# First dense branch: scores as three rounded passes, and the even transposes ahead of the scores

### Which function is being tuned?

```python
def _gqa_attend(q, k, v):
    b, n = q.shape[:2]
    qg = q.reshape(b, n, A_KV_HEADS, A_GROUP, HEAD_DIM)
    s = jnp.einsum('bqhgd,bkhd->bhgqk', qg, k).astype(jnp.float32) * (HEAD_DIM ** -0.5)
    p = jax.nn.softmax(s, axis=-1).astype(v.dtype)
    o = jnp.einsum('bhgqk,bkhd->bqhgd', p, v)
    return o.reshape(b, n, A_WIDTH)
```

### Which lines change?

In the projection, after the last placed unit, ACT rounds queries and keys of the first branch to a high part in four cuts of 896 columns (into the ring slot that the `kb` chunk has left), and DVE makes the low part in place in four cuts. The reload of that slot leaves SP's list in the projection and comes back in the next stage, behind a wait for all 32 scores of the branch. The scores of a unit are three rounded passes (high x high, low keys, low queries) over each piece of the keys, in turn for heads 0 and 1. The even transposes stand ahead of the scores in PE's list.

```diff
--- before.py
+++ after.py
@@ -1906,6 +1906,8 @@
     at = take("va", at, KT2, P)
     at = take("vb", at, KT2, BH * P)
     b["free"] = w[:, at:16384]
+    b["a_raw"] = w[:, 0:4 * S + 2 * KEYS]
+    b["a_high"], b["a_low"] = (k.arena_r[n][:, 0:4 * S + 2 * KEYS] for n in (FIRST["kb"] % NSLOT, NSLOT + 1))
@@ -1959,13 +1961,15 @@
+    a_cuts = [slice(n * 896, (n + 1) * 896) for n in range(4)]
+    a_high = len(split_order)
     def sync(sp):
         sp.wait_ge(out_product, ST)
         sp.dma_start(context, k.ctx_dram).then_inc(context_in, 16)
-        for c, after in (("qa", "qa"), ("kva", "qb"), ("qb", "vb"), ("kb", "kb"), ("vb", "vb")):
+        for c, after in (("qa", "qa"), ("kva", "qb"), ("qb", "vb"), ("vb", "vb")):
             sp.wait_ge(product, ends[after])
             k.load_chunk(sp, first + order.index(c) + NSLOT)
@@ -2045,6 +2049,11 @@
             if n < len(units):
                 unit(n)
+            if M < n <= M + len(a_cuts):
+                act.wait_ge(placed, ends["kva"])
+                act.wait_ge(product, ends["kb"])
+                cut = a_cuts[n - M - 1]
+                nc.scalar.activation(b["a_high"][:, cut], b["a_raw"][:, cut], ACT.Copy).then_inc(high, 1)
@@ -2120,6 +2129,10 @@
+        if not entry:
+            for n, cut in enumerate(a_cuts):
+                dve.wait_ge(high, a_high + n + 1)
+                V.tensor_tensor(b["a_low"][:, cut], b["a_raw"][:, cut], b["a_high"][:, cut].bitcast(F32), ALU.subtract)
@@ -2144,6 +2157,9 @@
+    queries, keys = ([x[:, lo:hi].rearrange("p (f s) -> p f s", f=f) for x in (b["a_high"], b["a_low"])]
+                     for lo, hi, f in ((0, 4 * S, 4), (4 * S, 4 * S + 2 * KEYS, 2)))
@@ -2160,21 +2176,22 @@
+        if 0 <= n - 2 < N:
+            turn(n - 2, 0)
         if n < N:
             i, g = units[n]
             for lo, hi in ((0, S), (S, KEYS)):
-                for e in range(2):
-                    if n >= 1 and lo == 0:
-                        pe.wait_ge(exped, 2 * (n - 1) + e + 1)
-                    rows = slice(HD * e, HD * (e + 1))
-                    j = nc.tensor.matmul(scores[e][:, lo:hi], b["qa"][rows, g, i * P:(i + 1) * P],
-                                         b["ka"][rows, g // 2, lo:hi], start=True, stop=True)
-                    if hi == KEYS:
-                        j.then_inc(score, 1)
+                for part, (q, c) in enumerate(((0, 0), (0, 1), (1, 0))):
+                    for e in range(2):
+                        if n >= 1 and lo == 0 and part == 0:
+                            pe.wait_ge(exped, 2 * (n - 1) + e + 1)
+                        rows = slice(HD * e, HD * (e + 1))
+                        j = nc.tensor.matmul(scores[e][:, lo:hi], queries[q][rows, g, i * P:(i + 1) * P],
+                                             keys[c][rows, g // 2, lo:hi], start=(part == 0), stop=(part == 2))
+                        if hi == KEYS and part == 2:
+                            j.then_inc(score, 1)
         if n < 2:
             keep_busy(k, 7, 4 - 2 * n)
-        if 0 <= n - 2 < N:
-            turn(n - 2, 0)
@@ -2575,6 +2592,8 @@
         def _(sp):
+            sp.wait_ge(a["score"], 2 * NA)
+            k.load_chunk(sp, FIRST["w_oa"])
             merge["sync"](sp)
             to["sync"](sp)
```

More of the change, by code:

```diff
@@ L2238, in gpsimd @@
                                         ALU.mult, ALU.mult).then_inc(scaled, 1)
-    return dict(N=N, tensor=tensor, vector=vector, scalar=scalar, gpsimd=gpsimd, exped=exped, turned=turned, placed_odd=placed_odd,
+    return dict(N=N, tensor=tensor, vector=vector, scalar=scalar, gpsimd=gpsimd, score=score, exped=exped, turned=turned, placed_odd=placed_odd,
                 product=product, kept=kept, scaled=scaled, inverse=inverse)
```

### Where does the old version spend its time?

How to read it: one execution, slowest core, us unless ns; L and a number is a source line. 1 busy time by engine, 2 the same in 40 slices (tenths; PEclk the granted TensorE clock), 3 DMA queues, 4 the chain that set the end, 5 groups by cost and what they waited for, 6 DMA issues and landing times.

```text
span 2934.6 us, 41345 instructions
## 1 busy us (share of the span) xinstructions
PE 2872.1 (98%) x14988; PEld 2304.5 (79%) x14988; DVE 2014.6 (69%) x2262; ACT 1602.4 (55%) x1749; POOL 543.9 (19%) x479
## 2 busy tenths in 40 slices
PE   8999999998999999999999899999999999999999
PEld 4688888765788888876788688888888888888887
DVE  8551234577622326836753699999999999999998
ACT  5242223336522324434632677777777777777775
POOL 1002100013112000003100232222232222222221
PEclk9899999998999999999999999999999999999999
DMA  8322322221132322110022799999999999999995
GB/s 349 149 101 93 122 87 86 90 74 44 38 121 87 119 97 93 58 72 1 1 86 87 259 403 386 386 386 386 386 386 386 386 386 378 386 386 380 381 383 220
DMA packets 88923, 638.87 MB, mean 218 GB/s; under 512 B 10448, under 2 KB 11664, under 8 KB 26096
## 3 DMA queue, kind: packets, MB, share of 16 engines
q1 hardware_dynamic: 78592, 599.97, 52.2%
q0 software_dynamic: 9936, 36.75, 4.7%
q10 hardware_dynamic: 288, 0.65, 0.1%
HBM read 611.28 MB, written 26.05 MB: 217 GB/s over the span
## 4 chain that ended last, share of the span: by engine, by line
PE 51%; DVE 3%; POOL 1%; issue 0%; ACT 0%; DMA 0%; SPq 0%; DVEq 0%; ACTq 0%
PE banks L263 15%; PE banks L265 15%; PE banks L264 15%; PE banks L2170 1%; PE banks L3346 1%; PE banks L3206 1%; PE banks L3328 1%; PE banks L2159 1%; DVE stat L2312 1%; PE banks L2186 1%; DVE arena_rounded L3225 1%; DVE arena L2325 0%; POOL arena L2366 0%; DMA arena_rounded<-bias_dram 0%; PE banks L3312 0%
## 5 line engine op out<-in xcount | busy, mean ns | idle before, releaser
L3225 DVE TENSOR_TENSOR arena_rounded<-arena,arena_rounded 128x2048 fp32r<-128x2048 f32 x420 | 950.6, 2285 | 89.4 <-ACT arena_rounded L3221 89.4
L3221 ACT ACTIVATE arena_rounded<-arena 128x2048 fp32r<-128x2048 f32 x420 | 801.5, 1918 | 207.8 <-PE banks L265 134.6
L263 PE MATMUL banks<-arena_rounded,operand_rounded 128*128 128x512 f32 (+1 forms) x2064 | 817.3, 396 | 2.7 <-DVE small_rounded L3517 1.3
L264 PE MATMUL banks<-arena_rounded,operand_rounded 128*128 128x512 f32 (+1 forms) x2064 | 801.7, 388 | 0.0
L265 PE MATMUL banks<-arena_rounded,operand_rounded 128*128 128x512 f32 (+1 forms) x1504 | 583.1, 388 | 0.0
L263 PEld LDWEIGHTS banks<-arena_rounded,operand_rounded 128*128 128x128 f32 x2064 | 387.9, 188 | 82.9 <-issue 3.5
L264 PEld LDWEIGHTS banks<-arena_rounded,operand_rounded 128*128 128x128 f32 x2064 | 388.2, 188 | 76.6 <-issue 1.0
L265 PEld LDWEIGHTS banks<-arena_rounded,operand_rounded 128*128 128x128 f32 x1504 | 282.5, 188 | 58.8
L264 PE MATMUL banks<-arena_rounded,arena_rounded 128*128 128x512 f32 (+1 forms) x688 | 266.0, 387 | 0.0
L263 PE MATMUL banks<-operand_rounded,arena_rounded 128*128 128x512 f32 (+2 forms) x712 | 265.8, 373 | 0.1
L265 PE MATMUL banks<-operand_rounded,arena_rounded 128*128 128x512 f32 (+2 forms) x712 | 263.5, 370 | 0.0
(11 more groups left out here) (519 smaller groups left out, 3874.0 us busy)
## 6 DMA issues: line engine op xcount, KB each, us to landing
arena<-in_gate SPq DMA_DIRECT2D x140, 1024.0 KB, 7.8
arena<-in_up SPq DMA_DIRECT2D x140, 1024.0 KB, 8.1
arena<-in_down SPq DMA_DIRECT2D x140, 1024.0 KB, 6.1
arena<-in_dense SPq DMA_DIRECT2D x62, 2048.0 KB, 7.6
arena<-in_dense SPq DMA_DIRECT2D x6, 1024.0 KB, 5.0
small<-in_rows SPq DMA_DIRECT2D x7, 512.0 KB, 7.5
resid<-in_x SPq DMA_DIRECT2D x4, 512.0 KB, 8.2
expert_sums<-operand SPq DMA_DIRECT2D x4, 512.0 KB, 4.0
```

The source lines that it names most:

```text
L263: nc.tensor.matmul(out, left[0], right[0], start=start, stop=False)
L264: nc.tensor.matmul(out, left[0], right[1], start=False, stop=False)
L3221: nc.scalar.activation(high[q % NHI], raw[:, q, :], ACT.Copy).then_inc(high_ready, 1)
L3225: nc.vector.tensor_tensor(low[q], raw[:, q, :], high[q % NHI].bitcast(F32), ALU.subtract).then_inc(low_ready, 1)
```

### What were the times without the change?

| | us |
|---|---|
| median of 3 runs | 2928.81 (2928.75 to 2931.53) |
| the profiled execution, its own time | 2936.49 |
| its span (first to last instruction) | 2934.6 |
| PE busy (matmuls) | 2872.1, 98% |
| weight loads busy | 2304.5, 79% |
| DVE, ACT, POOL busy | 2014.6, 1602.4, 543.9 |
| mean granted clock of TensorE | 0.99 of full speed |

### What happened to the run time?

Run time stayed within half a per cent, up by 0.22%.

The change takes 2934.46 us (median of 22 runs, 2930.08 to 2944.29), the kernel before 2928.74 (22 runs, 2927.03 to 2937.85). The ratio is 1.0022, with a 95% interval of 1.0015 to 1.003: 4.4 to 8.8 us slower. The median of the change lies 5.7 us above that of before, at the 5.9 us that I had set as the border of "no change", so the sign is known now and the size only roughly.

What follows compares the result with a forecast made beforehand. PE was taken to bound the steady unit (5.03 us), in a ring through ACT too. Terms +4.4, +0.6, -1.3, 0 and -0.4 gave +3.3 us: 2928.8 + 3.3 = 2932.1 us, own range 2929 to 2935, whole range 2927 to 2948.

Steps and rivals of the forecast that it cites:

- The wait in the new place: PE before the even transposes: idle 1.11 us in each of 13 rounds, until DVE has copied the odd ones.
- The size of the scores: PE time for a unit's scores in branch one: 1.24 us instead of 1.95, a gain of 0.71.
- a choice between two bounds: Rounded scores of a unit: 1.04 us if two row halves run at the same time (taken), 2.08 one after another.
- units 3 to 15: Steady part of branch one: twelve steps of 5.43 us, 65.2 instead of 60.73, +4.4 us.
- units 0 to 3: First rounds of branch one, set by latency: 13.41 instead of 12.78 us, +0.6.
- the end: From unit 15's scores to branch two's second: 8.80 instead of 10.06 us, -1.3, as the wait is gone.
- the border: Barrier at the projection's end: one of SP's three issues (1.28 us together) goes, -0.4 us.
- rounding: ACT and DVE cuts in the projection, at most 1.1 and 1.3 us each, hidden behind other work: 0.
- Each pass pays its load: Rival: every rounded score pass pays its weight load; scores 1.79, unit 5.98, about +12 us, 2941; chance 0.06.
- The heads one after another: Rival: rounded scores of both heads don't overlap; scores 2.28, unit 6.47, +19 us, 2948; chance 0.17.
- No wait: Rival: even transposes don't wait for DVE's copy, or it comes sooner; unit 4.32, some -10 us, 2918; chance 0.05.
- The clock: Rival: PE's clock falls with idle time and transposes; at half clock unit 9.8, +57 us, 2990; chance 0.02.

Runs made afterwards that it cites:

- e1: The changed kernel with the even transposes put back behind the scores, rounded passes kept; 2926.95 us, ratio 0.9987 to the kernel before.
- e2: The kernel before, fp32 scores kept, with only the even transposes moved ahead of the scores; 2942.48 us, ratio 1.0036.
- e6: The changed kernel with three banks for the transposes instead of two, one for the product, DVE's odd copy in two parts; 2917.05 us, ratio 0.9959.
- e4: The kernel before with the change's rounding cuts and moved load, scores still fp32, low part written to unread scratch; 2928.96 us, ratio 0.9997.
- e3: The changed kernel with each piece's three score passes listed for head 0, then for head 1, instead of in turn; 2941.01 us, ratio 1.002.
- e9: The three-bank kernel e6 with the even transposes back behind the scores; 2922.86 us in a single run.

### Why was the prediction right?

**The wait in the new place was the decisive step, and it holds.** Predicted was 1.11 us of idle time in each of 13 rounds, in front of the even transposes, released by DVE's copy. Measured: 1.14 in twelve of them, by the profile's count; the first, 2.0, belongs to the latency of the first rounds, which has its own term. On the prediction's own count (1.92 less 0.81 of work) it is 2.02 - 0.81 = 1.21. The step was 0.10 longer because I had taken 0.05 us from release to start, from an exp and a weight load, and it is 0.15 after this copy. The trace of before had a closer case that I did not use: there the transposes of the first round wait for ACT's copy, which ends at 1310.04, and they start at 1310.19.

```profile
1309.23 0.81 ACT L2222 ACTIVATE arena<-banks 128x768 f32<-128x768 f32 x1 [2.45 <-PE banks L2159]
1310.19 0.85 PE L2159 MATMUL banks<-const,arena 128*128 128x128 f32 x6 [0.99 <-ACT arena L2222]
```

e1, e2 and e6 confirm the cause from three sides.

**The size of the scores held, its make-up less so.** Predicted 1.24, measured 1.25. As row pairs of 0.23 and 0.12 us and one uncovered load (0.50 for the first pair against 0.39 for one record), the working was right. But I had written the whole 0.71 down as what rounded passes bring. e2 shows that 0.46 of it is the exp wait, which the move hides, and only 0.25 the passes; my own sentence of 1.49 us from head 1's weights on had the split in it. That the row halves of rounded matmuls overlap was a choice between two bounds, taken from fp32 work; no trace of before held such a matmul. For the sum the split of the 0.71 made no difference, for the question which part of the change to keep it is the main thing.

**The terms.** Predicted and measured against before: units 3 to 15 +4.4 and +5.3 (0.10 more of the late start and 0.01 of the scores, less 0.04 since the even transposes take 0.77 and not 0.81 up to the scores: 0.07, twelve times); units 0 to 3 +0.6 and +0.5; the end -1.3 and -1.2; the border -0.4 and -0.47; rounding 0 and 0. Together +3.3 and +4.2. The one term that was mis-sized is the release.

**What is left open.** The section explains +4.2 us; the medians differ by 5.7, and the interval is 4.4 to 8.8, so both the section's +4.2 and the forecast's +3.3 lie below it. Behind the section it takes 1488.6 us to the end in both traces, so the remaining 1.5 does not lie there. Ahead of it, where both kernels carry out the same code but for the hidden cuts, the execution of before took 7.1 us longer (1296.12 against 1288.99 to the last product): both hold stretches at half the clock (1.2 GHz), of other lengths in each (from 100 to 110 us the clock is 0.50 before and 0.96 in the change), so that part can't be compared to a microsecond. A pair with nearly the same time ahead is the change and e4 (1288.99 and 1289.14): they differ by 2933.56 - 2928.94 = 4.6 us in the time of the profiled executions, by 5.0 in their spans (2931.7 and 2926.7), and by 154.13 - 149.45 = 4.7 in the section. So no part of the change outside the section shows a cost. The rest may be the scatter of the medians; the runs don't settle it.

**The rivals.** *Each pass pays its load* would have made the scores 1.79 and the unit 5.98; they are 1.25 and 5.50. The rows of the weight loads show two pairs loaded while others run, in the same row halves:

```profile
1342.46 0.19 PEld L2189 LDWEIGHTS banks<-arena_rounded 64*128 64x128 f32 x2 [0.17 <-issue]
1342.57 0.42 PEld L2189 LDWEIGHTS banks<-arena_rounded,arena_rounded 64*128 64x128 f32 x4
```

The second passes' weights start to load at 1342.57, when the first passes (1342.46 to 1342.96) run in both row halves. This speaks against the rule of the Trainium skill (TensorE: Matmul & The Clock Gate, "The mechanism" of part 3) that a load overlaps running matmuls only where the row group differs. Only the first load of a unit is bare. *The heads one after another*: in the change the pairs start together, and even a list written head by head (e3) doesn't serialize them. *No wait*: the 13 waits refute it; e6 shows what no wait gives, 4.22 us a unit (I had worked out 4.32). *The clock*: 1.00 throughout, with PE idle for 13.7 of 66.05 us and transposes for 1.6 of each 5.5. The Trainium skill (same page, "Part 4: PE-mode transpose") remarks that a transpose doesn't count as busy in the same way; here the clock did not fall.

### What carries over to other kernels?

Before you move work ahead of something, look at what that something was covering: here the scores covered a copy that frees the banks of the moved transposes, and the idle time that appears is the copy's latency less the work left between. Here splitting the shared buffer took the wait away (4.22 us a unit), where another order only shortened it (4.97); with three banks the same move gains 7.9 us in the section (e9 to e6) where it loses 8.2 with two (e1 to the change). And test a change that has two parts one part at a time: here the rounded passes bring 0.25 us a unit in any place, and the move costs 0.72 or brings 0.56, depending on the banks.

### What was not expected of the hardware?

- **Matmuls of different row halves pass each other.** In e3 a list with three passes of head 0 and then three of head 1 ran pairwise and took 5.51 us a unit, like the list in turn (5.50). The Trainium skill (TensorE: Matmul & The Clock Gate, "The mechanism" of part 3) states that matmuls start in the list's order without reordering; the rows of e3 show otherwise for starts, and nothing was tested on ends. A matmul that waits for a semaphore did hold back those behind it (unit 1 of the change).
- **Rounded matmuls on 64 rows overlap completely.** Two of 512 columns in different row halves go in the 0.23 us of one on all 128 rows (two pairs from 1342.80 to 1343.26), and two of 256 in 0.12 (1343.26 to 1343.38). The prediction had taken this without a row that shows it.
- **From release to start it took 0.15 us** behind DVE's 768-column copy (1347.04 to 1347.19), and 0.15 behind ACT's copy in the trace of before, against 0.05 behind an exp. An exp has two rows, and the 0.05 counts from the end of its second (1302.69); from the end of its first, 1301.70 + 0.89 = 1302.59, it is 0.15 too. Which of the two releases PE wasn't tested.
